# Head scales among the gate products, attention reordered, query copies on another engine, and returns and norm sums at the end of the experts

### Which function is being tuned?

```python
# first block: joint input product, then
kk = heads(k * k_k)
kk = kk * rsqrt(max(sum(kk * kk), 1e-12))           # per head, for the delta rule
k_c, q_x, k_x = rms_norm(heads(...), k_g or q_g)    # per head, for the attention
p = softmax(concatenate([s_lat + bias, s_ctx])); o = p @ v
s = s * w_t - s_kk * (kk_t * a_t) + v_t * k_t       # delta rule, 512 steps in chunks, two directions
merged = sigmoid(gate_a) * (y_a @ proj_a) + sigmoid(gate_b) * (y_b @ proj_b)
out = out + gate[:, e] * (silu(t @ w1[e]) * (t @ w3[e]) @ w2[e])   # 16 experts, two per token
# second block, at its entry and in each of its two layers
x = layer_norm(x, ln_in_g, ln_in_b)
h = x @ w_in                                        # four mixers and their gates
```

### What was edited?

- The head scales are no longer a stage: their sums, roots and products are woven into the input product, in the tiles of the gates. Sums go to four quarters of 32 output columns, spreads are read from four quarters of 32 rows. The gates use three banks of PSUM in place of eight. Loads of constants stand earlier, and three weights of the delta rule are loaded in the attention.
- In the attention the scores of two steps ahead stand before the turn, the diagonals of the next step before the next additions, and scores and diagonals have six places in place of four.
- In the delta rule the copies of turned queries go from ScalarE to VectorE, and VectorE's `blend` and `operands` of the next step stand later.
- After the last expert most matmuls that return rows stand before the last evictions, and both sums of the norm are matmuls of ones over all eight channel tiles.
- In the mixers the first high half and the low halves of x are shared out over ScalarE, VectorE and GpSimd, and the first product starts by parts.

```diff
-    NB = 8
+    FEW = 3
+    home = [j % 8 if j < few else (j - few) % FEW for j in range(len(jobs))]
+    before = [max((i for i in range(j) if home[i] == home[j]), default=None) for j in range(len(jobs))]
+    def emptied(pe, b):
+        i = max(i for i in range(few) if home[i] == b)
+        S.wait(pe, out_of[by[i]], upto[by[i]][i])
+    def filled(eng, j):
+        for e in "av":
+            S.wait(eng, out_of[e], upto[e][j])
...
-                        if j >= NB:
-                            S.wait(pe, out_of[by[j - NB]], upto[by[j - NB]][j - NB])
+                        if before[j] is not None:
+                            i = before[j]
+                            S.wait(pe, out_of[by[i]], upto[by[i]][i])
...
+                    if js[-1] == of_tile[tile][-1]:
+                        scales[1](S, pe, tile, emptied)
...
+SQUARES = 10
+GROUPS = (range(0, 4), range(4, 8), range(8, SQUARES))
+SUMS_AT, SPREAD_AT, SCALED_AT = (13, 14, 15), (18, 19, 20), (19, 20, 21)
+def head_scales(C, Z, Q, kk, held, root, jobs, later):
...
+    pick, back, limits = Q["pick"], Q["back"], Q["limits"]
+    quarter = lambda n: slice(32 * (n % 4), 32 * (n % 4) + 32)
+    wide = lambda a, n: a[:, 2 * n:2 * n + 2, :].rearrange("p a c -> p (a c)")
+    def loads(S, sp):
+        sp.wait_ge(S["rest"], 2 * MOD_REST)
+        for dst, src in later:
+            sp.dma_start(dst, src).then_inc(S["later"], 16)
+        sp.wait_ge(S["later"], 16 * len(later))
+    def sums(S, pe, tile, emptied):
+        for g, group in enumerate(GROUPS):
+            if tile == SUMS_AT[g]:
+                if g == 0:
+                    emptied(pe, 3)
+                    pe.wait_ge(S["ahead"], Q["ahead"])
+                pe.wait_ge(S["head_squares"], group[-1] + 1)
+                for q in range(2):
+                    for n in group:
+                        ins = pe.matmul(bank[3][quarter(n), 0:SEQ], pick[:, 2 * (n // 4) + q, :],
+                                        held(n)[:, q * SEQ:(q + 1) * SEQ], start=(g == q == 0),
+                                        stop=(q == 1 and n >= SQUARES - 4))
+                ins.then_inc(S["head_sums"], 1)
+            if tile == SPREAD_AT[g]:
+                if g == 0:
+                    for b in range(4, 8):
+                        emptied(pe, b)
+                    pe.wait_ge(S["head_inverse"], 1)
+                else:
+                    pe.wait_ge(S["head_scaled"], group[0])
+                for q in range(2):
+                    for n in group:
+                        ins = pe.matmul(bank[4 + n % 4][:, q * SEQ:(q + 1) * SEQ], back[quarter(n), 2 * (n // 4) + q, :],
+                                        root[quarter(n), :], start=True, stop=True)
+                ins.then_inc(S["head_spread"], 1)
+    def squares(S, act, tile, filled):
+        for g, group in enumerate(GROUPS):
+            if tile == SUMS_AT[g] - 1:
+                for n in group:
+                    if n >= 6:
+                        act.wait_ge(S["head_sums"], (n - 6) // 4 + 1)
+                    if n < 2:
+                        filled(act, jobs["q"] + 2 * n + 1)
+                        act.activation(held(n), wide(Z["q"], n), ACT.Square).then_inc(S["head_squares"], 1)
+                    elif n < 6:
+                        filled(act, jobs["kb"] + n - 2)
+                        act.activation(held(n), Z["kb"][:, n - 2, :], ACT.Square).then_inc(S["head_squares"], 1)
+                    else:
+                        filled(act, jobs["k"] + n - 6)
+                        act.activation(held(n), Z["k"][:, n - 6, :], ACT.Square, scale=C.v["k_k"][:, n - 6:n - 5])\
+                           .then_inc(S["head_squares"], 1)
+        if tile == SUMS_AT[-1] + 1:
+            act.wait_ge(S["head_raised"], 1)
+            act.activation(root, root, ACT.Sqrt, scale=limits[:, 1:2], bias=limits[:, 2:3]).then_inc(S["head_root"], 1)
+    def scaled(S, dve, tile):
+        if tile == SUMS_AT[-1] + 1:
+            dve.tensor_scalar(C.v["q_g"], C.v["q_g"], HD ** -0.5, None, ALU.mult).then_inc(S["q_gain"], 1)
+            dve.wait_ge(S["head_sums"], len(GROUPS))
+            dve.tensor_scalar(root, bank[3][:, 0:SEQ], limits[:, 0:1], None, ALU.max).then_inc(S["head_raised"], 1)
+        if tile == SUMS_AT[-1] + 2:
+            dve.wait_ge(S["head_root"], 1)
+            dve.reciprocal(root, root).then_inc(S["head_inverse"], 1)
+        for g, group in enumerate(GROUPS):
+            if tile != SCALED_AT[g]:
+                continue
+            dve.wait_ge(S["head_spread"], g + 1)
+            for n in group:
+                src = bank[4 + n % 4]
+                if n < 2:
+                    dve.wait_ge(S["q_gain"], 1)
                     for q in range(2):
+                        p = 2 * n + q
+                        ins = dve.scalar_tensor_tensor(out=Z["q"][:, p, :], in0=Z["q"][:, p, :],
+                                                       scalar=C.v["q_g"][:, p:p + 1], in1=src[:, q * SEQ:(q + 1) * SEQ],
+                                                       op0=ALU.mult, op1=ALU.mult)
+                elif n < 6:
+                    p = n - 2
+                    ins = dve.scalar_tensor_tensor(out=Z["kb"][:, p, :], in0=Z["kb"][:, p, :], scalar=C.v["k_g"][:, p:p + 1],
+                                                   in1=src[:, :], op0=ALU.mult, op1=ALU.mult)
+                else:
+                    p = n - 6
+                    ins = dve.scalar_tensor_tensor(out=kk[:, p, :], in0=Z["k"][:, p, :], scalar=C.v["k_k"][:, p:p + 1],
+                                                   in1=src[:, :], op0=ALU.mult, op1=ALU.mult)
+                ins.then_inc(S["head_scaled"], 1)
+    return loads, sums, squares, scaled
...
                     if s == 1:
                         for n, (d, what) in enumerate(turns):
-                            act.wait_ge(S["turned"], n + 1)
-                            src = tbank(n)[:, :]
-                            if what == "q":
-                                for j in range(2):
-                                    to = units(RQ, d)[:, :, 0:CH].rearrange("p (a j) t -> p a j t", j=2)[:, :, j, :]
-                                    of = src.rearrange("p (a i c) -> p a i c", a=PAIRS, i=2)
-                                    act.activation(to[half(0)], of[half(0), :, j, :], ACT.Copy)
-                                    ins = act.activation(to[half(1)], of[half(1), :, 1 - j, :], ACT.Copy)
-                            else:
-                                ins = act.activation((btok if what == "b" else ktok)[:, d, :], src, ACT.Copy)
-                            ins.then_inc(S["tok"], 1)
+                            if what != "q":
+                                act.wait_ge(S["turned"], n + 1)
+                                act.activation((btok if what == "b" else ktok)[:, d, :], tbank(n)[:, :], ACT.Copy)\
+                                   .then_inc(S["tok"], 1)
...
                     ins.then_inc(S["summed"], 1)
+                def query_out(d):
+                    n = turns.index((d, "q"))
+                    dve.wait_ge(S["turned"], n + 1)
+                    for j in range(2):
+                        to = units(RQ, d)[:, :, 0:CH].rearrange("p (a j) t -> p a j t", j=2)[:, :, j, :]
+                        of = tbank(n)[:, :].rearrange("p (a i c) -> p a i c", a=PAIRS, i=2)
+                        dve.tensor_copy(to[half(0)], of[half(0), :, j, :])
+                        ins = dve.tensor_copy(to[half(1)], of[half(1), :, 1 - j, :])
+                    ins.then_inc(S["tok_q"], 1)
...
                 for s in range(1, SQ):
                     for b in range(NG):
                         advance_sums(s, b ^ 1)
-                    if s == 1 and not last:
+                    if s == 1:
+                        for d in range(2):
+                            query_out(d)
+                    if s == 2 and not last:
                         for d in range(2):
                             blend(step + 1, d)
-                    if s == 3 and not last:
-                        operands(step + 1, 0)
                 for b in range(0, NG, 2):
                     advance_sums(SQ, b)
                 if not last:
-                    operands(step + 1, 1)
+                    for d in range(2):
+                        operands(step + 1, d)
...
-        sc = sb("na_scores", [P, 4, ALL])
+        HELD = 6
+        sc = sb("na_scores", [P, HELD, ALL])
         pT = sb("na_probsT", [P, 4, ALL])
-        diag = sb("na_inverse", [P, 4, P])
+        diag = sb("na_inverse", [P, HELD, P])
...
                 for m in range(M):
-                    turn(m)
                     if m + 2 < M:
                         scores(m + 2)
+                    turn(m)
...
                     dve.wait_ge(S["scores"], m + 1)
-                    S.wait(dve, "turned", 2 * m - 2)
+                    S.wait(dve, "turned", 2 * m - 4)
                     for n in (2 * m, 2 * m + 1):
```

(185 more changed lines are left out.)

115 lines of the change are left out of this document (10 added, 105 removed).

### What did one profiled run look like?

How to read it: one execution, slowest core, us unless ns; L and a number is a source line. 1 busy time by engine, 2 the same in 40 slices (tenths; PEclk the granted TensorE clock), 3 DMA queues, 4 the chain that set the end, 5 groups by cost and what they waited for, 6 DMA issues and landing times. The chain is left out here.

```text
span 2941.2 us, 45583 instructions
## 1 busy us (share of the span) xinstructions
PE 2581.1 (88%) x18150; PEld 1833.3 (62%) x18150; DVE 1987.0 (68%) x4124; ACT 1180.6 (40%) x2302; POOL 686.0 (23%) x599
## 2 busy tenths in 40 slices
PE   7997787989999899998998777879999999777887
PEld 5895677778888688984553323338998555333333
DVE  5554776569999656577777777655656777777764
ACT  4234564358888444532222222234453222222222
POOL 0001110000005000014444444510000444444442
PEclk9999999989999999999999999999999999999988
DMA  7641000349999443369999999984335999999997
GB/s 306 248 171 44 3 4 4 123 181 372 371 373 366 174 142 119 131 253 422 421 416 421 422 421 421 421 332 145 126 144 216 419 421 420 421 421 422 421 421 287
DMA packets 122567, 835.81 MB, mean 284 GB/s; under 512 B 15370, under 2 KB 20396, under 8 KB 21748
## 3 DMA queue, kind: packets, MB, share of 16 engines
q0 software_dynamic: 77600, 564.43, 46.4%
q1 hardware_dynamic: 44756, 268.48, 24.1%
HBM read 831.54 MB, written 1.05 MB: 283 GB/s over the span
## 5 line engine op out<-in xcount | busy, mean ns | idle before, releaser
L3126 PE MATMUL bank<-uv_rows,z_o 128*128 128x512 f32 x872 | 423.7, 631 | 84.5 <-ACT z_o L3254 84.3
L3469 DVE CUSTOM_DVE_ANT_0 uv_rows<-uv_rows,ring 128x1024 f32<-128x1024 f32 x218 | 265.6, 1224 | 159.4 <-DMA uv_rows<-in_peer_uv,peer_index 159.4
L3126 PEld LDWEIGHTS bank<-uv_rows,z_o 128*128 128x128 f32 x872 | 172.2, 202 | 312.8 <-issue 203.5
L3006 POOL DMA_INDIRECT uv_rows<-in_peer_uv,peer_index x218 | 251.6, 1154 | 394.2 <-PE bank L3126 239.3
L3126 PE MATMUL bank<-query_weights,z_o 128*128 128x512 f32 x544 | 270.6, 648 | 50.9 <-ACT z_o L3254 50.8
L3126 PE MATMUL bank<-z_mg,z_o 128*128 128x512 f32 x528 | 257.4, 632 | 62.8 <-ACT z_o L3254 62.8
L3248 ACT ACTIVATE peer_gelu<-peer_act 128x4 f32<-128x4 f32 (+2 forms) x134 | 27.5, 205 | 702.3 <-DVE peer_act L3469 702.3
L1827 DVE TENSOR_TENSOR moe_halves<-ring,moe_halves 128x1024 fp32r<-128x1024 f32 x240 | 285.5, 1221 | 29.8 <-ACT moe_halves L1751 27.5
L3254 ACT ACTIVATE z_o<-square,peer_wts 128x128 f32<-128x128 f32 x512 | 164.4, 390 | 255.5 <-DVE peer_wts L3483 240.3
L1751 ACT ACTIVATE moe_halves<-ring 128x1024 fp32r<-128x1024 f32 x240 | 248.9, 1060 | 42.4 <-PE bank L154 42.3
L2660 DVE TENSOR_TENSOR x_weights<-ring,x_weights 128x1024 fp32r<-128x1024 f32 x116 | 140.6, 1224 | 157.9 <-ACT x_weights L2500 157.5
(11 more groups left out here) (646 smaller groups left out, 5504.2 us busy)
## 6 DMA issues: line engine op xcount, KB each, us to landing
ring<-in_moe SPq DMA_DIRECT2D x96, 1024.0 KB, 6.6
ring<-in_w_in SPq DMA_DIRECT2D x80, 1024.0 KB, 4.9
ring<-in_mod_rows SPq DMA_DIRECT2D x16, 1024.0 KB, 4.9
ring<-in_w_out SPq DMA_DIRECT2D x12, 1024.0 KB, 8.6
ring<-in_mod_w SPq DMA_DIRECT2D x8, 1024.0 KB, 11.0
ring<-in_w_branch SPq DMA_DIRECT2D x8, 1024.0 KB, 8.6
query_weights<-in_peer_wq SPq DMA_DIRECT2D x8, 1024.0 KB, 11.5
ring<-in_peer_wq SPq DMA_DIRECT2D x6, 1024.0 KB, 6.5
```

The costliest lines, as they stand in the source:

```text
L3006: pool.indirect_dma_start(out=row(j), out_offset=None, in_=A["peer_uv"], in_offset=bass.IndirectOffsetOnAxis(ap=index[:, g, k:k + 1], axis ...
L3126: ins = pe.matmul(bank[2 * t + c][:, :], diag[:, q % 2, i, :], row(j)[:, D + c * 512:D + (c + 1) * 512], start=(j % (PH * TOPK) == 0), sto ...
L3469: dve.tensor_tensor_reduce(u, u, xtok[:, t, :], 1.0, 0.0, ALU.mult, ALU.add, acts[:, g % 2, j % TOPK:j % TOPK + 1]).then_inc(S["dots"], 1)
```

### How long did it take before?

| what | before |
|---|---|
| median of three runs | 2937.69 us (2935.97 to 2938.73) |
| the profiled execution | 2942.93 us |
| its span | 2941.2 us |
| TensorE busy | 2581.1 us (88%) |
| VectorE busy | 1987.0 us (68%) |
| ScalarE busy | 1180.6 us (40%) |
| TensorE busy from 100 to 200 us (input product) | 97.33 us |
| TensorE busy from 200 to 300 us (scales, attention) | 78.63 us |
| TensorE busy from 300 to 400 us (delta rule) | 77.74 us |

### What happened to the run time?

New time over old: 0.988, so faster.

| what | before | after |
|---|---|---|
| median | 2938.03 us (2935.97 to 2938.73, 4 runs) | 2902.10 us (2900.23 to 2903.73, 4 runs) |
| the profiled execution | 2942.93 us | 2903.73 us |
| its span | 2941.2 us | 2901.7 us |
| TensorE, VectorE, ScalarE busy | 2581.1, 1987.0, 1180.6 us | 2560.5, 1996.6, 1168.4 us |

After to before is 0.988, with a 95% interval of 0.9865 to 0.9895: 35.9 us less by the medians. The profiled execution of before took longer than any of the four runs in the table, so the two spans lie 39.5 us apart.

A forecast was written before the change was run, and what follows sets the result against it. Where the change acts, TensorE or a chain around it was taken to set the time. Gains of 12, 6, 3, 6 and 3 us sum to 30 us off 2937.7: 2908 us, range 2895 to 2922.

The forecast's parts named there:

- Attention: Attention's steady steps: with scores first and diagonals early TensorE alone remains, 4.8 us a step in place of 5.5, 6 us gained.
- Head scales: Separate stage of about 20 us put among the gates, quarter matmuls overlapping at 5.5 us plus 2 to 3 us stalls: 12 us gained.
- Delta rule: Delta order: query copies moved to VectorE take back some of TensorE's 12.0 us wait for ScalarE's powers: 3 us gained.
- The first half: Delta rule: moving the query copies to VectorE takes back some of TensorE's 12.0 us wait for ScalarE's powers.
- The sign of the second half: Delta rule: both operands standing late on VectorE counted against the gain, within the net 3 us; no size of its own.
- End of the experts: Last evictions to norm, 984.44 to 1005.42: most returns start early and VectorE's additions become matmuls of ones, 6 us gained.
- Mixers: First products of both mixer layers start some 1.5 us sooner each: 3 us gained.
- The strongest way to the other side: Quarter matmuls don't overlap (18 us back), squares starve weight splits, late operands hold delta steps: 2945 us; chance of slower 0.03.

### Why was the prediction right, and where its sizes were off?

Predicted were 2908 us (2895 to 2922) and faster; measured were 2902.1 us in place of 2938.0. Two causes make most of the gain. The attention gives 12.7 us of the 39.5 us between the two traces. There TensorE's waiting went: its idle time fell from 15.75 us to 4.64, its busy time hardly (34.70 to 33.12 us). This is shown by undoing it: with the old order of scores and diagonals put back, everything else changed, the kernel took 2913.3 us in place of 2902.1, and the attention 50.9 us in place of 37.8, its steps again 5.51 us with a wait of 3.21 us of VectorE for the scores. The head scales give 11.2 us. There TensorE was busy before and after, and its work became shorter: 20 matmuls that spread the roots took 8.90 us alone and 3.43 us where four of them run in different quarters. Over the whole span TensorE's busy time fell by 20.6 us and its idle time by 18.9.

**Attention, 6 us predicted, 12.7 measured: the term that was mis-sized most.** The forecast said that with scores first and diagonals early TensorE alone remains. This holds: a step now costs 4.06 us, in which TensorE is busy throughout. The estimate of 4.8 us a step was a guess where the trace had the number: TensorE was busy 12.4 us in three steps of before (16.5 us), which makes 4.1 a step. The second part missed was the beginning. From the first score addition to that of the fourth step 5.6 us were gained (16.77 to 11.19), more than three steady steps bring (4.4); the other five steps at 1.45 make the rest. With the diagonals alone put back the attention took 41.2 us: about 9.6 of the 13.1 us are the scores', 3.4 the diagonals'. In four further executions with the changed order it took 36.7 to 38.1 us.

**Head scales, 12 us predicted, 11.2 measured: right, by two errors that nearly cancel.** The forecast took away a stage of about 20 us and gave back 5.5 us (twelve rounds of 0.46 us, each of up to four matmuls in different quarters) and 2 to 3 us of stalls for ScalarE's squares. The stage went: the gap from the copy of the last gate to the attention fell from 21.5 us to 2.2. The quarters do overlap, but the six groups of two rounds sum to 6.6 us, 0.55 a round. The stalls hardly show: TensorE has no wait in the gate products that names the scales. The last gate was copied out at 227.38 us in place of 219.22, 8.2 us later. Of these, 0.6 were there ahead of the first group (the last copy of `z_vb` starts at 174.60 in place of 174.00), 6.6 are the groups, and 0.9 lie between the groups and the products around them. No run undid this part alone. In seven executions with the changed scales the attention began at 226.2 to 230.1 us, before at 241.1.

**Delta rule, 3 us predicted, 7.9 measured: mis-sized, for want of a term for the clock.** The forecast was that the copies of queries leave ScalarE, for whose powers TensorE waited 12.0 us, and that the next step's operands, now late on VectorE, take some of it back. The first half holds: 1.7 of the 12.0 us are left, with 9.9 us of waiting for VectorE (2.2 before) in their place. TensorE's idle time in the whole delta rule fell by 3.2 us (54.70 to 51.47), about the size forecast. The other 4.7 us are busy time: the same 6657 records took 186.48 us and then 181.82, at a mean granted clock of 0.95 and 0.97. After a wait of 2.69 us before, for example, TensorE was granted 0.69 over the next 5.5 us; after the change the wait at that place is 1.80 us and the clock stays at 1.00. This isn't so each time: two other waits of before, of 2.63 and 2.58 us, left the clock at 1.00. In five executions of the changed delta rule the busy time was 178.9 to 182.7 us, the idle time 48.5 to 53.7 and the whole 227.5 to 235.1, so the size of either part is known to some us only.

The sign of the second half is not borne out: late work on VectorE makes room. With the copies left on VectorE but the blend and the operands early again, TensorE stood 5.9 us once in each of the first three steps, these took 15 us more together, and the delta rule 247.2 us, longer than the 241.2 of before. These waits are the blend's; for the operands alone no run shows it. With the copies on ScalarE and the other work late it took 237.5, with the whole change 233.3.

**End of the experts, 6 us predicted, 6.3 measured from the last evictions (7.7 from the last weight split): right.** The forecast was that most returns start early and that VectorE's additions become matmuls. TensorE's waits between the split and the reciprocal fell from about 8.6 us to 1.9, the largest of which was 5.3 us for VectorE's additions; these are matmuls of ones now. The granted clock of the stretch rose from 0.81 to 1.00. In four of five further executions of this code it was 0.93, the norm's second sum took 1.7 us longer, and the gain was 4.6 us from the last evictions. No run undid this part alone, so how it divides into early returns and matmuls of ones was not tested.

**Mixers, 3 us predicted, nothing measured: wrong.** The forecast was that the first products of both layers start some 1.5 us sooner each. They did: 1.8 us sooner behind the norm's scaling in the first layer (7.23 us in place of 9.02) and 1.8 behind the write of x in the second (4.79 in place of 6.63). What failed is the step from a sooner start to a sooner end, which overlooked the clock and the new engine. In the first layer TensorE stood 3.03 us at the start of the block (1.46 before) and another 2.00 us for a low half that GpSimd makes, and the product then ran at half clock. The products of the two layers, before and then after:

```profile
1016.22:1019.35 3.13, 3.13 (x26) 3.13 (x27) 3.13 (x3) 1.45 (x2) 0.00 (x0) 1.00 0.95 355
1978.54:1981.97 3.43, 3.43 (x28) 3.19 (x27) 3.21 (x3) 1.39 (x2) 0.00 (x0) 1.00 0.97 348
```

```profile
974.88:980.75 5.87, 5.87 (x26) 5.62 (x27) 5.87 (x8) 2.28 (x4) 1.60 (x2) 0.52 0.99 356
1938.71:1943.99 5.28, 5.28 (x26) 5.02 (x27) 5.28 (x8) 2.28 (x4) 1.60 (x2) 0.58 1.02 363
```

So the first layer lost 0.95 us up to the first copy of x's squares, and the second stayed the same (15.21 and 15.22 us from the write of x to that copy). In four further executions of this code the first layer's stretch took 18.9 to 20.0 us, against 19.06 before. Matmuls of filling on both sides of the idle time put the first product at 4.11 us and its end 1.8 us sooner than in the profiled execution, 0.7 to 0.8 sooner than in three others; filling behind the idle time alone, four matmuls in place of one, ended 0.6 us later than the profiled execution, since the fillers then ran slowly.

**What the prediction did not name** is the start of the merge, 1.7 us slower in the profiled execution: TensorE waits there 2.0 us for a small load that is issued at the block's start, where it waited 0.3 before. TensorE's timeline at that place before, and then after:

```profile
537.57 1.99 PE L1191 MATMUL bank<-z_lg,g_lora 128*128 128x256 f32 x8 [0.34 <-DMA y_back<-in_head_back]
```

```profile
505.76 3.47 PE L1207 MATMUL bank<-z_lg,g_lora 128*128 128x256 f32 x8 [2.00 <-DMA y_back<-in_head_back]
```

The wait ends 4.8 us after the start in both, and the busy time of this part is 8.3 us in both. The matmuls ahead of the load ran at a granted clock of 0.62 before and at 1.00 after, so they were through sooner; behind the wait the clock fell to 0.69, and what had been won was lost again. It is no fixed cost of the change: in six further executions of the same merge this part took 8.4, 8.6, 8.7, 8.8, 10.4 and 10.4 us, against 8.6 before.

The strongest way to the other side did not come about: the quarters overlap, no weight split is seen to starve, and with the next step's work late the delta rule is shorter than before.

### What carries over to other kernels?

Where an engine at full busy time would need 12.4 us for three steps that take 16.5, the order in which it issues is worth the difference: put what feeds the next step's longest chain ahead of what only waits for the current one, and take the forecast of the new step from the busy time, not from a guess between the two. Moving work from one engine to another and moving it later in the step have to be weighed together: here the first alone lost 6 us in one execution, and both together won 8. Before counting a sooner start as won, look for idle time of TensorE ahead of it, after which its clock may fall: both first products of the mixers started 1.8 us sooner, and neither ended sooner in the trace. And look at several executions before calling a shift of 1 or 2 us the change's own: the same start of the merge took 8.4 to 10.4 us.

### What did the runs show of the hardware?

- A granted clock that falls in one execution need not fall in the next. In the last delta step TensorE waited 2.20 us at one place in two executions of the same code; after it the clock was 0.70 in the one and 1.00 in the other, and the step took 60.10 us (mean clock 0.94) and 55.72. Stages view of the first behind the wait, and of the second over the step and behind the wait:

```profile
458.34:464.00 5.66, 5.66 (x118) 5.51 (x119) 2.98 (x8) 3.36 (x9) 0.00 (x0) 0.70 0.02 4
```

```profile
442.99:498.71 55.72, 40.96 (x1701) 38.65 (x1693) 38.25 (x91) 24.77 (x68) 0.00 (x0) 1.00 0.02 4
459.29:465.00 5.71, 5.71 (x196) 5.48 (x200) 4.29 (x11) 4.06 (x11) 0.00 (x0) 1.00 0.03 7
```

- VectorE's short subtractions took 2.6 times as long while GpSimd made the same. At the start of the mixers after the change three of GpSimd's (128x256) took 3.27 us, 1.09 each. Of five of VectorE's, the three beside them came 0.87 us apart, and the last two, with GpSimd done, took 0.34 each (3.35 us less 2.68, over two); before the change, with GpSimd idle, VectorE took 0.35 each (2.77 us for eight).

```profile
973.21 3.27 POOL L2327 TENSOR_TENSOR x_halves<-xT,x_halves 128x256 fp32r<-128x256 f32 x3 [44.49 <-ACT x_halves L2686]
```

```profile
974.08 3.35 DVE L2889 TENSOR_TENSOR x_halves<-xT,x_halves 128x256 fp32r<-128x256 f32 x5
```

  The first three of these five alone:

```profile
974.08 2.68 DVE L2889 TENSOR_TENSOR x_halves<-xT,x_halves 128x256 fp32r<-128x256 f32 x3
```

  The Trainium skill, page "GPSIMD Engine Reference", section "Elementwise — side-by-side cycle accounting", gives GpSimd 1.96 times VectorE's time for an addition of 2,048 elements. The 1.09 us here were taken with VectorE at work beside it, and no run has GpSimd's subtraction alone, so none shows this ratio.
